# Down-projection loads of a mixture-of-experts stage issued from the scalar engine's queue

**Trace summary.** One profiled execution on the slowest core, in us unless ns is written; L12 is line 12 of the kernel. 1 busy time (PEld: TensorE's weight loads), 2 busy tenths in 40 slices (PEclk: granted clock), 3 DMA queues, 4 the chain that ended last, 5 costly groups with the idle time before them and its releaser, 6 DMA issues.

```text
span 1403.1 us, 19082 instructions
## 1 busy us (share of the span) xinstructions
PE 1383.0 (99%) x6678; PEld 1145.5 (82%) x6678; DVE 1113.4 (79%) x938; ACT 940.9 (67%) x876; POOL 59.8 (4%) x77
## 2 busy tenths in 40 slices
PE   9999999999999999999999999999999999999997
PEld 7987888888877888888888888888888888888885
DVE  6775554556657888888888888888888888888897
ACT  5665434444556777777777777777777777777774
POOL 2001000000002100000000000000000000001000
PEclk9999999999999999999999999999999999999999
DMA  9944877655544999999999999999999999999993
GB/s 334 362 151 166 280 243 242 239 193 170 162 150 133 399 395 393 391 393 374 364 393 378 371 392 382 373 377 394 363 374 397 381 372 393 388 368 387 395 395 119
DMA packets 200719, 453.33 MB, mean 323 GB/s; under 512 B 7569, under 2 KB 30290, under 8 KB 200674
## 3 DMA queue, kind: packets, MB, share of 16 engines
q1 hardware_dynamic: 193280, 426.27, 83.0%
q0 software_dynamic: 7184, 26.38, 5.0%
q10 hardware_dynamic: 210, 0.08, 0.0%
HBM read 432.26 MB, written 20.45 MB: 323 GB/s over the span
## 4 chain that ended last, share of the span: by engine, by line
PE 80%; issue 16%; DVE 2%; ACT 1%; DMA 1%; POOL 1%; ACTq 0%; POOLq 0%; DVEq 0%
PE ps L933 24%; PE ps L935 24%; PE ps L934 24%; PE ps L1030 2%; PE ps L1473 1%; PE ps L1031 1%; PE ps L1063 1%; POOL qk L515 1%; PE ps L995 1%; ACT w_hi L533 1%; DVE w_lo L1635 0%; DMA y_rows<-v 0%; PE ps L1202 0%; PE ps L1438 0%; DMA pT<-in_diff_subln 0%
## 5 line engine op out<-in xcount | busy, mean ns | idle before, releaser
L1635 DVE TENSOR_TENSOR w_lo<-raw,w_hi 128x2048 fp32r<-128x2048 f32 x399 | 908.0, 2290 | 175.4 <-ACT w_hi L533 174.3
L533 ACT ACTIVATE w_hi<-raw 128x2048 fp32r<-128x2048 f32 x399 | 764.8, 1919 | 249.0 <-PE ps L935 221.0
L933 PE MATMUL ps<-w_hi,hT 128*128 128x512 f32 x1184 | 471.1, 398 | 0.8 <-DVE w_lo L1635 0.4
L935 PE MATMUL ps<-w_hi,hT 128*128 128x512 f32 x1184 | 462.4, 391 | 0.0
L934 PE MATMUL ps<-w_lo,hT 128*128 128x512 f32 x1184 | 461.3, 390 | 0.0
L935 PEld LDWEIGHTS ps<-w_hi,hT 128*128 128x128 f32 x1184 | 222.2, 188 | 47.9
L933 PEld LDWEIGHTS ps<-w_hi,hT 128*128 128x128 f32 x1184 | 222.4, 188 | 47.0 <-issue 1.3
L934 PEld LDWEIGHTS ps<-w_lo,hT 128*128 128x128 f32 x1184 | 222.7, 188 | 43.4
L933 PE MATMUL ps<-w_hi,aT_hi 128*128 128x512 f32 x520 | 202.5, 389 | 0.0
L935 PE MATMUL ps<-w_hi,aT_lo 128*128 128x512 f32 x520 | 202.4, 389 | 0.0
L934 PE MATMUL ps<-w_lo,aT_hi 128*128 128x512 f32 x520 | 202.3, 389 | 0.0
(11 more groups left out here) (223 smaller groups left out, 856.1 us busy)
## 6 DMA issues: line engine op xcount, KB each, us to landing
raw<-in_moe_w_gate_up SPq DMA_DIRECT2D x224, 1024.0 KB, 7.9
raw<-in_moe_w_down SPq DMA_DIRECT2D x112, 1024.0 KB, 7.1
raw<-in_dense_w_gate_up SPq DMA_DIRECT2D x22, 1024.0 KB, 5.8
raw<-in_chunk_w_qkv SPq DMA_DIRECT2D x12, 1024.0 KB, 5.1
raw<-in_diff_w_qkv SPq DMA_DIRECT2D x11, 1024.0 KB, 16.6
raw<-in_dense_w_down SPq DMA_DIRECT2D x11, 1024.0 KB, 4.8
y_rows<-qk POOLq DMA_DIRECT2D x9, 512.0 KB, 6.9
raw<-in_diff_w_o SPq DMA_DIRECT2D x4, 1024.0 KB, 12.1
```

What stands on the lines that cost most here:

```text
L533: act.activation(w_hi[:, at.split, :], raw[:, at.raw, :], ACT.Copy).then_inc(hi_ready, 1)
L933: pe.matmul(o, hi_a, hi_b, start=start, stop=False)
L935: return pe.matmul(o, lo_a, hi_b, start=False, stop=stop)
L1635: dve.tensor_tensor(w_lo[:, at.split, :], raw[:, at.raw, :], w_hi[:, at.split, :].bitcast(F32), ALU.subtract).then_inc(lo_ready, 1)
```

**Starting point.**

| what | value |
|---|---|
| median of 3 runs | 1405.83 us |
| profiled execution, its own time | 1404.95 us |
| its span, granted TensorE clock | 1403.1 us, 0.997 |
| PE, DVE, ACT busy in the span | 1383.0, 1113.4, 940.9 us |
| loads of expert weights: gate and up, down | 224 and 112, 1024 KB each |
| traffic from 458 to 474 us, as the expert stage begins | 411 GB/s |
| one issue of a load by the scalar engine, at the start of the kernel | 0.41 us |
| one issue of a load by SyncE | 0.37 us |

**Computes.**

```python
D_MODEL, SEQ, N_EXPERTS, TOP_K, FF_EXPERT = 1024, 256, 8, 2, 3584

def swiglu(h, w_gate_up, w_down):
    g, u = jnp.split(h @ w_gate_up, 2, axis=-1)
    return (jax.nn.silu(g) * u) @ w_down

def moe_swiglu(h, router, w_gate_up, w_down):
    ...
    for e in range(N_EXPERTS):
        y = y + combine[:, e:e + 1] * swiglu(hf, w_gate_up[e], w_down[e])
    return y.reshape(B, S, D)
```

**Patch.** The two down units of a chunk are loaded by the scalar engine, from its own DMA queue. It issues both, each after a wait for its slot, between `hi(u + 1)` and `hi(u + 2)` of the same step; those of the last chunk come after `hi(u + 4)` of the last step. SyncE keeps the gate and up units, and no longer waits for the slots of the down units. Slots, semaphores and arithmetic are as before. The path that works the experts again when a slot list overflows keeps its loads on SyncE.

```diff
             def load_step(e, c, blk):
 
                 load_expert(At(U_MOE + 4, blk + c), e, c + 1)
+
+            def load_again_step(e, c, blk):
+
+                load_expert(At(U_MOE + 4, blk + c), e, c + 1)
                 load_expert_down(At(U_MOE + 8, blk + c), e, c)
...
                     load_expert(At(U_MOE + 4, blk + (N_ECH - 1)), e + 1, 0)
-                    load_expert_down(At(U_MOE + 8, blk + (N_ECH - 1)), e, N_ECH - 1)
                 e, blk = N_EXPERTS - 1, (N_EXPERTS - 1) * N_ECH
                 with sp.Fori(0, N_ECH - 1) as c:
                     load_step(e, c, blk)
-                load_expert_down(At(U_MOE + 4, blk + N_ECH - 1), e, N_ECH - 1)
...
-            def ff_step(q, y_of=None, gathers=None):
+            def load_down(at, q):
+
+                for j in range(2):
+                    u = at + j
+                    act.wait_ge(lo_ready, u.count(-RAW))
+                    dst = raw[:, u.raw, :].rearrange("p (a b) -> p a b", a=2)
+                    act.dma_start(dst, bass.AP(a["moe_w_down"].tensor, q * (ECH * D) + j * (256 * D),
+                                               [[D, P], [P * D, 2], [1, D]])).then_inc(raw_full[u.raw], 16)
+
+            def ff_step(q, y_of=None, gathers=None, loads=True, last=False):
                 u = At(U_MOE + 4, q)
                 hi(u + 1)
+                if loads:
+                    load_down(u + 4, q)
                 if y_of is not None:
                     y_copy(y_of, u + -1)
                 hi(u + 2)
...
-                for j in range(4, 7):
-                    hi(u + j)
+                hi(u + 4)
+                if last:
+                    load_down(u + 6, q + 1)
+                hi(u + 5)
+                hi(u + 6)
...
-                with act.Fori(1, N_ECH - 1) as c:
+                with act.Fori(1, N_ECH - 2) as c:
                     ff_step(blk + c)
+                ff_step(blk + N_ECH - 2, last=True)
```

More of the change, by code:

```diff
@@ L387, in load_again @@
                     with sp.Fori(0, N_ECH - 1) as c:
-                        load_step(e, c, blk)
+                        load_again_step(e, c, blk)
                     load_expert_down(At(U_MOE + E_UNITS - 2, blk), e, N_ECH - 1)
@@ L858, in ff_step @@
                 expert_aT(q)
-                for j in range(4, 7):
-                    hi(u + j)
+                hi(u + 4)
[3 more added lines that the diff above has]
+                hi(u + 6)
             def chunks(blk):
                 with act.Fori(0, N_ECH - 1) as c:
-                    ff_step(blk + c)
+                    ff_step(blk + c, loads=False)
                 hi(At(U_MOE + E_UNITS - 1, blk))
```

**After the run.** The kernel now needs 0.84% more time.

With the change the kernel takes 1417.73 us, the median of 4 runs (1415.6 to 1418.42), against 1406.13 us (1404.0 to 1407.13): the ratio is 1.0084, with a 95% interval of 1.0071 to 1.0096. It is slower by about 12 us. The profiled execution took 1417.62 us, its span is 1415.8 us against 1403.1, 12.7 us more, and TensorE's mean granted clock 0.994 against 0.997.

The account below looks back on a forecast made before the run. The prediction took TensorE to set the time, with the DMA engines full too at 384 GB/s. To an unchanged 1405.5 us it added 11 us over the steps and about 1 us at the end: 1418 us, range 1403.5 to 1485.

Parts of the forecast that it names:

- a small loss in every step: Expert stage: down loads, issued later, land slightly late, costing 0.2 us a step on average, 11 us in all.
- the bursts: Extra traffic, as at the row transfers of each expert, said to come on top of the step losses; no size given.
- Nothing could be won: Expert stage: TensorE is busy 440.00 of 440 us and never waits for SyncE, so moving 0.37 us issues saves nothing.
- the forecast's better case: Each step: the down queue gets two thirds of the engines; its two loads land after 6.1 and 9.9 us, just in time.
- the mechanism of the forecast: Each step: down loads issued 5.0 and 3.3 us later, with about 7.75 and 10.5 us to land, come too late.
- The forecast's way to no change: Down loads, spared the queue behind gate loads, always land in time: 1405.5 us, unchanged; chance 0.42 for within 0.2%.
- the last two loads: Kernel end: the last two down loads have under 5 us to land, costing about 1 us.

**Why the prediction came out, and which step of it failed.**

**The time.** The forecast was 1418 us, slower, in a range of 1403.5 to 1485 us; measured were 1417.73 us. Direction and size came out. The path by which they were reached did not: the main term of the sum, a small loss in every step, was almost nothing, and the bursts, which had no size of their own in it, made 11.1 of 12.7 us. That the number is so near is luck, within a range of some 80 us.

**What was right.** Nothing could be won, since TensorE was already busy for 440.00 of 440 us in the expert stage, and what the change costs it costs through the landing of loads in a memory traffic that is nearly full. The share was nearly right too: in the forecast's better case the down queue got two thirds of the bytes beside a gate load. In a quiet step with the change, 884 to 888 us, it moved 1.00 MB and SyncE's queue 0.63 MB, 61% to 39%. The packet counts are near each other, 271 and 307, and the down loads' rows are 4 KB long and the others' 2 KB. With three queues at work, in the burst from 1307 to 1314 us, they are 299, 299 and 295. The Trainium skill, DMA: Bandwidth & Descriptors, Queues, rings and completion order, says that each DMA engine goes round robin between the queues that have work, a packet at a time; these counts agree with that, closely in the burst and roughly in the quiet step.

**What failed: a small loss in every step.** The forecast took 0.2 us a step, 11 us over 56 steps, because the down loads would land just too late; bursts were to come on top, without a size of their own. Of the 47 steps between the two bursts 45 lost 0.1 us together. Two lost 1.1 us, and only there did the mechanism of the forecast show: the scalar engine waited 1.3 us for a down load at 602 us and 1.8 us for one at 738 us. As a mere average over the stage 0.2 us a step comes out, but two bursts made it. Elsewhere between the bursts the down loads cost TensorE nothing: in a quiet step they landed after 5.0 and 7.5 us, where the forecast's better case had 6.1 and 9.9, and there were 9.1 us from the issue to the first use. Part of that error is where the issue falls: the scalar engine's sequencer issued the pair at 879.56 us, 0.14 us after the start of the operation written ahead of it (879.42 to 881.34), and not behind its end, which gave back 1.8 us: the pair left 3.2 and 1.7 us later than before, not 5.0 and 3.3.

**The cause of the slowdown.** Nearly all of it is made at two bursts of row transfers, of 2 MB each: the stores of token rows near 460 us and the loads of result rows near 1300 us, which the order and the timing of loads before rode out and the new ones do not. With both bursts cut out of the changed kernel, each transfer replaced by a plain one of 64 columns, it took 1406.2 us, a ratio of 1.000 (0.9991 to 1.001) to the kernel before; with the second alone cut, 1409.86 us. The same cuts on the kernel before left it at 1404.84 us, so they save next to nothing themselves. Against that the changed kernel with both cuts is 1.4 us slower, little above the noise. In both traces two steps outside the bursts, which end at 611 and 747 us, lose 1.1 and 0.9 us; there the scalar engine waits for a down load that comes late. TensorE's waits in the kernel after, from 1300 to 1330 us (waited for: us in total, times, longest):

```profile
ACT w_hi L535 <- DMA raw<-in_moe_w_gate_up: 7.3, 1, 7.3
...
PE ps L950 <- DVE w_lo L1652: 5.0, 1, 5.0
```

One gate load that took 18.4 us to land, against at most 12.1 us for any unit before, held up the scalar engine for 7.3 us, with it VectorE, and TensorE for 5.0 us. The granted clock then stood at 0.51 from 1318.66 to 1324.0, close to the 1.2 GHz level, which cost another 2.6 us (5.34 x 0.49). With the 3.4 us of the first burst that is 11.0 us of the 12.7 us of span.

**Which load was late, and why.** In the second burst it was not a down load, which the forecast watched, but a gate and up load, whose issue the change does not touch. In the first burst the scalar engine waited mostly for gate and up loads too. Its waits for loads with the change, from 458 to 500 us:

```profile
ACT w_hi L535 <- DMA raw<-in_moe_w_gate_up: 7.8, 5, 2.6
...
ACT w_hi L535 <- DMA raw<-in_moe_w_down: 2.7, 2, 2.1
```

The larger part is the second queue. With the down loads on the scalar engine's queue but issued as early as before, the kernel took 1412.8 us, 7.1 us more than the kernel before the change. The second queue breaks the order: down loads that are wanted later are served beside the gate load, and the total rate stays the same. From 1307 to 1314 us the gate and up loads got 0.57 MB and the down loads 1.16 MB, and one gate load was issued 6.6 us before a down load and landed 1.2 us after it. The smaller part is the late issue. With the down loads on SyncE's queue, in order, but as late as with the change, it took 1409.02 us, 3.9 us more. There the gate loads took 9.7 us to land in the median instead of 7.9; that they do so because they queue behind a pair that comes late is argued from the order of the queue. The two add up to 10.9 us where the change costs 11.6. Burst by burst, from one trace of each kernel, the sum is rougher: the second queue alone and the lateness alone lost 5.4 and 1.1 us at the first burst, where the change lost 3.4, and 3.9 and 3.1 us at the second, where it lost 7.7. The gate unit that took 18.4 us to land took 9.7 before the change, 14.0 with lateness alone and 15.4 with the second queue alone, so at that place the two count about alike. Lateness grows dear fast: 2 us later still, in one queue, the kernel took 1419.26 us. Gate loads then landed after 11.0 us in the median instead of 7.9, and 3.5 us of that loss came at the very end, where the change loses 0.1 us. From issue to the scalar engine's use a unit has about 12 us (before the change, a load issued at 888.06 us was wanted at 900.38).

**Two rivals.** The forecast's way to no change was that the down loads, spared the queue behind the gate loads, always land in time. In 45 of the 47 steps between the bursts they came soon enough for TensorE; the flaw was to look only at them. A drop of throughput through the use of two queues is not seen either: 405 GB/s in the second burst with the change, 407 before. The Trainium skill, DMA: Bandwidth & Descriptors, Issuing engines are not separate DMA queues, has it that a second issuing engine only saves the time that the sequencer needs to start the transfers; the equal rates agree, and here the time that SyncE needs for its issues was never on the path.

**The end of the kernel.** The forecast had about 1 us for the last two loads, which had under 5 us left. They cost nothing: they landed after 4.8 and 6.9 us, and the lateness stays at 12.7 us from the last step to the end of the span, to within 0.1 us.

**What to carry to other kernels.**

Here one queue that was filled in the order of use also kept that order; a second queue gave its loads a share of the engines at once, and it was then the loads left in the first that came late. So ask of a moved load not only whether it still lands in time, but whose place it takes, and count each unit's margin from issue to use (12 us here) against the worst landing, found where other traffic joins, not against the median. A kernel whose TensorE is full shows no sign of how little of that margin is left: from 500 to 1280 us it was busy for 780.00 us before and 779.55 after, and nearly all of the loss lay in two places outside.

**What the runs showed of the hardware that was not expected.**

- A DMA issue placed behind an operation in the scalar engine's program is not held by it: it went out 0.14 us after the start of an operation of 1.92 us, in a step in the middle (879.42 us), and 0.13 us after in the second burst (1302.38 us). Waits ahead of it count, the operation itself did not.
- The stall costs more than its length. After 5.0 us without work TensorE ran its next matmuls 0.43 us apart instead of 0.23, at a granted clock of 0.51, so 5.0 us of waiting became 7.6 us.
- One issue on the scalar engine took 0.38 us in most cases, as one of SyncE did (0.37 us). In the bursts an issue can take longer: one of SyncE, at 460.7 us with the change, took 1.69 us, and one in the run with the same lateness in one queue, at 1305.2 us, 3.5 us.
- Three queues with work got the same number of packets (299, 299 and 295 from 1307 to 1314 us) and not of bytes (1.16, 1.09 and 0.57 MB): the queue whose rows are 2 KB long got half of what the others got, whose rows are 4 KB.
